# Attention loop of a hybrid layer: ScalarE takes the exponentials of a step ahead of the copy of an older step

## The chip, the cores and the metric

The kernel runs on one core of a Trainium2 chip. The metric is the device time of one execution in microseconds. Engines are named PE (TensorE, matrix multiplies and transposes), PEld (its weight loads), DVE (VectorE), ACT (ScalarE), POOL (GpSimd) and SP (SyncE, which issues most transfers).

## The reference, cut to what matters

One layer is computed for 128 context tokens and 512 latent tokens, with shared weights: a modulated norm, an input projection, windowed attention beside a gated spatial mixer, an output projection, and a mixture of 32 experts with two experts per token. The part that the change touches is the attention. Latent queries attend in one softmax to a window of neighbours and to all context keys, with a learned sink per head:

```
s_loc = jnp.einsum('bqhgd,bmhd->bhgqm', q_blk, k_loc) * SCALE
s_loc = jnp.where(valid, s_loc, NEG_INF)
s_ctx = jnp.einsum('bqhgd,bchd->bhgqc', q_blk, k_ctx) * SCALE
p = _sink_softmax(jnp.concatenate([s_loc, s_ctx], axis=-1), sink)
return (jnp.einsum('bhgqm,bmhd->bqhgd', p[..., :3 * BLOCK], v_loc)
        + jnp.einsum('bhgqc,bchd->bqhgd', p[..., 3 * BLOCK:], v_ctx))
```

## The kernel before, in words

The kernel has a program for each engine, written by hand; an engine does its instructions in the order written and waits on semaphores. The tokens are five tiles of 128 (tile 0 is the context). The eight heads are four pairs of one head of each of two key groups. Attention is one loop over 20 steps t (NT = 20), tile t // 4, pair t % 4. A tile's scores are 1 block of 128 keys wide for tile 0, 3 blocks for tiles 1 and 4, and 4 blocks for tiles 2 and 3.

One step goes through four engines, and each engine's loop holds several steps at once:

- PE, `scores(t)` (line 698): the scores of both key groups, into PSUM banks 2 * (t % 2) + a.
- DVE, `row_max(t)` (lines 1174 to 1183): adds the mask, writes `probs`, takes the row's maximum, and makes `sink_arg`.
- ACT, `exps(t)` (lines 1552 and 1554): waits for `sink_arg`; one small exponential and two of the full width, with sums.
- DVE, `normalise(t)`, one step later; then POOL scales `probs` (line 1721) and raises `p_norm`.
- PE, `turn_p(t)`, three steps after `scores(t)` in the same loop: 128x128 transposes (helper at line 518) of group a = 0 and then a = 1 into bank 5 + u % 3 with u = 2 * t + a. From u = 3 on it waits until the copy of u - 3 has emptied the bank: `pt_even` counts the copies of ACT, `pt_odd` those of DVE.
- ACT, `p_out(t)` (line 1564), copies the bank of a = 0 to `p_t`; DVE's `p_out(t)` (line 1196) that of a = 1.
- PE, `values(m)` (line 723), for steps 2 * m and 2 * m + 1 together, when both copies of both are done; it stands at the end of PE's iterations t = 2 * m + 5. ACT's `values_out(m)` (line 1570) copies the result to `mix_t`.

So in PE's iteration t stand, in this order, `scores(t)`, the two halves of `turn_p(t - 3)`, and for odd t from 5 on `values`. The wait of the second half:

```
u = 2 * t + a
if u >= 3:
    pe.wait_ge(pt_odd if (u - 3) % 2 else pt_even, (u - 3) // 2 + 1)
```

For the second half of `turn_p(t - 3)` this is ACT's `p_out(t - 4)`. Near the end, PE's iteration 22 begins with `out_proj(0, 0)` (line 746). Behind the loop come the output projection, the router and the experts, whose weights arrive by transfers from SP's queue; the loads beyond the first three experts start only after the output projection.

Of the kernel before, what the change touches and what calls it, by code (L numbers as in the profile page):

```python
# [109 lines left out]
def hybrid_dit_step(  # L110
# [4 lines left out]
    with ExitStack() as ctx:  # L115
# [1349 lines left out]
        def _(act):  # L1465
# [77 lines left out]
            NT = TILES * PAIRS  # L1543
            MX, NM, SA, SUM, ES, DEN, INV = range(7)

            def width(t):
                i = t // PAIRS
                return P * (1 if i == 0 else 3 if i in (1, 4) else 4)

            def exps(t):  # L1550
                act.wait_ge(sink_arg, t + 1)
                act.activation(att_stats[:, ES, t, :], att_stats[:, SA, t, :], ACT.Exp)
                for a in range(KVH):
                    last = act.activation(probs[:, t % 4, a, 0:width(t)], probs[:, t % 4, a, 0:width(t)], ACT.Exp,
                                          bias=att_stats[:, NM, t, a:a + 1], scale=SCALE,
                                          accum_out=att_stats[:, SUM, t, a:a + 1])
                last.then_inc(exp_done, 1)

            def p_out(t):
                if t >= 4:  # L1560
                    act.wait_ge(pv_mm, t // 2 - 1)
                w = width(t)
                act.wait_ge(pt_tr, 2 * t + 1)
                act.copy(p_t[:, (t // 2) % 2, 0, 0:w // P, t % 2, :],
                         ps[:, 5 + (2 * t) % 3, 0:w].rearrange("p (x q) -> p x q", q=P)).then_inc(pt_even, 1)

            def values_out(m):
                act.wait_ge(pv_mm, m + 1)
                i, g = m // 2, 2 * (m % 2)
                act.copy(mix_t[:, g:g + 2, i * P:(i + 1) * P], ps[:, 4, 0:2 * P].rearrange("p (g q) -> p g q", q=P)).then_inc(pv_cp, 1)  # L1570

            for t in range(NT + 4):
                if 3 <= t < NT + 3:
                    p_out(t - 3)
                if t < NT:
                    exps(t)
                if t >= 5 and t % 2 == 1:
                    values_out((t - 5) // 2)

# [276 lines left out]
```

## Time and profile before

| what | value |
|---|---|
| median of 3 runs | 642.01 us (639.3 to 646.6) |
| the profiled execution | 639.3 us, span 637.4 us |
| PE busy | 539.1 us (85% of the span) |
| DVE, ACT, POOL busy | 182.9, 150.7, 175.4 us |
| attention loop | about 189.7 to 240.9 us |
| granted PE clock, mean | 0.954 of full speed |

The profile is of one execution. Times in it are counted from the start of its span. A row of a timeline merges equal instructions in a row; neighbouring PE rows overlap by some 0.07 us, since the end of a matmul is modelled with its tail. What stands in brackets behind a row is the idle time of the engine just before it, and what ended it.

### The profile page before, as it was taken

The numbers are of one execution on the slowest core, as the hardware profiler recorded it, in microseconds if no ns is written. First come the engines' busy times: TensorE is split into PE (matmuls) and PEld (weight loads), VectorE is DVE, ScalarE is ACT, GpSimd is POOL, SyncE is SP. The second block draws the span as 40 slices with busy tenths as digits, with TensorE's granted clock in tenths as the row PEclk, the third lists the DMA queues.
The fourth block names the chain that finished last, engine by engine and source line by source line (L and its number), as shares of the span: only waits on it lengthen the run. The fifth ranks groups of instructions, "written<-read, shape, count | busy, mean of one in ns | idle before, by whom it ended". The sixth has DMA issues, their size and how long they took to land.

```text
span 637.4 us, 10100 instructions
## 1 busy us (share of the span) xinstructions
PE 539.1 (85%) x3527; PEld 308.3 (48%) x3527; DVE 182.9 (29%) x572; ACT 150.7 (24%) x375; POOL 175.4 (28%) x242
## 2 busy tenths in 40 slices
PE   0689999999989999999997899899997878878700
PEld 0644684454575664555553465565653434434300
DVE  1311160001348871344466211111111101111026
ACT  2511031012127870322221111112111111111133
POOL 1100000014404441344444333243333223320214
PEclk9999999999997999999996999999999888999955
DMA  8999626070499602441194999999999999999278
GB/s 295 360 369 386 229 66 229 0 263 1 139 257 408 256 2 95 169 166 64 50 347 156 343 407 407 406 408 402 400 398 401 382 400 394 406 408 407 84 310 199
DMA packets 57091, 173.21 MB, mean 272 GB/s; under 512 B 5756, under 2 KB 7476, under 8 KB 56128
## 3 DMA queue, kind: packets, MB, share of 16 engines
q1 hardware_dynamic: 48512, 153.76, 63.9%
q0 software_dynamic: 7184, 15.70, 7.8%
q10 hardware_dynamic: 1328, 2.87, 1.1%
q8 instruction: 40, 0.66, 0.4%
q14 instruction: 27, 0.22, 0.1%
HBM read 163.75 MB, written 16.68 MB: 283 GB/s over the span
## 4 chain that ended last, share of the span: by engine, by line
PE 54%; DMA 35%; DVE 4%; SPq 2%; issue 2%; ACT 1%; POOL 1%; POOLq 0%; ACTq 0%; DVEq 0%
DMA ring<-in_w_down_dram 15%; PE ps L746 11%; PE ps L639 11%; PE ps L518 7%; PE ps L596 5%; DMA w_6d<-in_w_down_dram 5%; PE ps L893 4%; PE ps L537 4%; DMA ring<-in_w_mod_dram 3%; PE ps L621 3%; PE ps L698 3%; DMA w_7d<-in_w_down_dram 3%; DMA w<-in_w_down_dram 3%; PE ps L723 2%; DMA ring<-in_w_up_dram 2%
## 5 line engine op out<-in xcount | busy, mean ns | idle before, releaser
L893 PE MATMUL ps<-ring,xt 128*64 128x256 f32 x704 | 83.6, 391 | 15.4 <-DMA ring<-in_w_up_dram 10.4
L893 PEld LDWEIGHTS ps<-ring,xt 128*64 128x64 f32 x704 | 55.4, 140 | 49.7 <-DMA ring<-in_w_up_dram 16.6
L639 PE MATMUL ps<-ring,h_t 128*128 128x512 f32 x160 | 69.5, 593 | 0.0
L1407 DVE TENSOR_TENSOR hid<-act_g,ps 128x128 f32<-128x128 f32 x32 | 9.2, 288 | 195.7 <-ACT act_g L1635 195.7
L893 PE MATMUL ps<-w,xt 128*64 128x256 f32 x416 | 50.9, 400 | 9.9 <-DMA w<-in_w_up_dram 7.9
L746 PE MATMUL ps<-ring,mix_t 128*128 128x512 f32 x120 | 53.6, 596 | 0.0
L1762 POOL DMA_INDIRECT expert_results<-y_sb,idx_out x32 | 32.7, 1021 | 60.3 <-ACT y_sb L1649 51.0
L893 PEld LDWEIGHTS ps<-w,xt 128*64 128x64 f32 x416 | 33.6, 144 | 31.6 <-DMA w<-in_w_up_dram 12.2
L639 PEld LDWEIGHTS ps<-ring,h_t 128*128 128x128 f32 x160 | 30.1, 190 | 36.8 <-issue 36.8
L1693 POOL TENSOR_TENSOR gm_stats<-gm_stats,half_pow 128x8 f32<-128x8 f32 x5 | 9.7, 1941 | 124.4 <-DVE gm_stats L1129 124.4
L1753 POOL DMA_INDIRECT xg<-h_rows,idx_in x32 | 33.4, 1043 | 28.2 <-POOL idx_in L1751 22.7
L1635 ACT ACTIVATE act_g<-ps 128x128 f32<-128x128 f32 x32 | 8.9, 278 | 135.1 <-PE ps L893 135.1
L901 PE MATMUL ps<-ring,hid_t 128*64 128x512 f32 x160 | 38.7, 605 | 1.4 <-ACT hid_t L1645 1.4
L596 PE MATMUL ps<-ring,h_t 128*128 128x512 f32 x80 | 35.2, 596 | 2.2 <-issue 2.2
L746 PEld LDWEIGHTS ps<-ring,mix_t 128*128 128x128 f32 x120 | 22.2, 190 | 25.8 <-issue 25.7
L1649 ACT COPY y_sb<-ps 128x512 f32<-128x512 f32 x32 | 18.8, 586 | 66.6 <-PE ps L901 66.6
L1721 POOL TENSOR_SCALAR probs<-probs,att_stats 128x384 f32<-128x384 f32 (+2 forms) x40 | 22.9, 586 | 42.0 <-DVE att_stats L1188 42.0
L537 PE MATMUL ps<-ring,cond 128*32 128x128 f32 x768 | 25.1, 286 | 8.2 <-DMA ring<-in_w_mod_dram 6.7
L1693 POOL TENSOR_TENSOR stats<-stats,half_pow 128x1 f32<-128x1 f32 (+1 forms) x16 | 13.0, 812 | 56.8 <-DVE stats L1232 39.7
L537 PEld LDWEIGHTS ps<-ring,cond 128*32 128x32 f32 x768 | 22.0, 115 | 12.4 <-issue 12.1
L1751 POOL COPY idx_in<-src_row 128x1 uint32<-128x1 uint32 x29 | 6.6, 228 | 72.6 <-PE ps L518 72.6
L596 PEld LDWEIGHTS ps<-ring,h_t 128*128 128x128 f32 x80 | 14.9, 190 | 20.3 <-issue 20.3
(242 smaller groups left out, 728.4 us busy)
## 6 DMA issues: line engine op xcount, KB each, us to landing
ring<-in_w_mod_dram SPq DMA_DIRECT2D x12, 2048.0 KB, 15.3
ring<-in_w_gate_dram SPq DMA_DIRECT2D x20, 1024.0 KB, 9.4
ring<-in_w_up_dram SPq DMA_DIRECT2D x20, 1024.0 KB, 14.2
ring<-in_w_down_dram SPq DMA_DIRECT2D x20, 1024.0 KB, 16.4
w<-in_w_gate_dram SPq DMA_DIRECT2D x12, 1024.0 KB, 8.3
w<-in_w_up_dram SPq DMA_DIRECT2D x12, 1024.0 KB, 13.5
y_back<-expert_results SPq DMA_DIRECT2D x5, 1024.0 KB, 9.0
ring<-in_w_in_dram SPq DMA_DIRECT2D x2, 2048.0 KB, 18.7
```

Of the source, the lines that this page charges most:

```text
L518: return pe.matmul(out, in_, ident[0:n_in, 0:n_in], is_transpose=True, start=True, stop=True)
L537: last = pe.matmul(ps[32 * g:32 * g + 32, b % 2, 0:P], cond[:, k, :], w[:, k, g * P:(g + 1) * P], start=(k == 0), stop=(k == KC - 1))
L596: last = pe.matmul(ps[:, 3 + i, 0:ATT], h_t[:, k, i * P:(i + 1) * P], w_q[:, k, :], start=(k == 0), stop=(k == KC - 1))
L621: last = pe.matmul(ps[:, i % 2, 0:2 * KVW], h_t[:, k, i * P:(i + 1) * P], w_kv[:, k, :], start=(k == 0), stop=(k == KC - 1))
L639: last = pe.matmul(ps[:, 4 + u % 4, :], h_t[:, k, i * P:(i + 1) * P], w[:, k, :], start=(k == 0), stop=(k == KC - 1))
L746: last = pe.matmul(ps[:, 2 * (i % 2) + hh, :], mix_t[:, k, i * P:(i + 1) * P], rhs, start=(k == 0), stop=(k == KC - 1))
L893: last = pe.matmul(bank[fh * SLOT:(fh + 1) * SLOT, 0:FE].rearrange("p (a f) -> p a f", a=2), x_t[:, k % 4, (k // 4) * SLOT:(k // 4 + 1) * ...
L901: last = pe.matmul(bank[ch * SLOT:(ch + 1) * SLOT, :], h[:, fh * SLOT:(fh + 1) * SLOT], w[:, fh, ch * 512:(ch + 1) * 512], start=(fh == 0) ...
L1693: pool.tensor_tensor(dst, src, half_pow[:, 0:n], ALU.pow).then_inc(done, 1)
L1721: last = pool.tensor_scalar(p, p, att_stats[:, INV, t, a:a + 1], 1.0, ALU.mult, ALU.mult)
L1753: pool.indirect_dma_start(xg[:, j, :], None, h2_halves, bass.IndirectOffsetOnAxis(ap=idx_in[:, j, 0:1], axis=0), bounds_check=2 * TILES * ...
L1762: pool.indirect_dma_start(y_halves, bass.IndirectOffsetOnAxis(ap=idx_out[:, c, 0:1], axis=0), y_buf(e), None, bounds_check=2 * TOPK * TILE ...
```

## The change

In ACT's attention loop the call of `exps(t)` moves ahead of the call of `p_out(t - 3)`. Nothing else is changed.

```diff
             for t in range(NT + 4):
+                if t < NT:
+                    exps(t)
                 if 3 <= t < NT + 3:
                     p_out(t - 3)
-                if t < NT:
-                    exps(t)
                 if t >= 5 and t % 2 == 1:
                     values_out((t - 5) // 2)
```

On ACT's queue, before, around steps 14 and 15 (COPY p_t is `p_out`, here of steps 11, 12 and 13; the pair L1552 and L1554 is `exps`, of 14 and 15; COPY mix_t is `values_out` of 5):

```order
L1564 COPY p_t<-ps 128x4x128 [waits pt_tr,pv_mm]
L1552 ACTIVATE att_stats<-att_stats 128x2 [waits sink_arg]
L1554 ACTIVATE probs,att_stats<-probs,att_stats 128x512 x2
L1564 COPY p_t<-ps 128x4x128 [waits pt_tr,pv_mm]
L1552 ACTIVATE att_stats<-att_stats 128x2 [waits sink_arg]
L1554 ACTIVATE probs,att_stats<-probs,att_stats 128x512 x2
L1570 COPY mix_t<-ps 128x2x128 [waits pv_mm]
L1564 COPY p_t<-ps 128x4x128 [waits pt_tr,pv_mm]
```

And the same steps of ACT after the change:

```order
L1552 ACTIVATE att_stats<-att_stats 128x2 [waits sink_arg]
L1554 ACTIVATE probs,att_stats<-probs,att_stats 128x512 x2
L1564 COPY p_t<-ps 128x4x128 [waits pt_tr,pv_mm]
L1552 ACTIVATE att_stats<-att_stats 128x2 [waits sink_arg]
L1554 ACTIVATE probs,att_stats<-probs,att_stats 128x512 x2
L1564 COPY p_t<-ps 128x4x128 [waits pt_tr,pv_mm]
L1570 COPY mix_t<-ps 128x2x128 [waits pv_mm]
```

The copy of step 11 stood ahead of the exponentials of step 14 and now stands behind them; that of step 12 stood ahead of those of step 15 and now stands behind.

PE's queue is the same before and after. This is its iteration t = 15 and the start of the next: the scores of step 15, the two halves of `turn_p(12)`, of which the second waits for `pt_even`, `values(5)`, and the first of `scores(16)`:

```order
L698 MATMUL ps<-k_t,q_t 128x128 [waits masked]
L698 MATMUL ps<-k_t,q_t 128x128
L698 MATMUL ps<-k_t,q_t 128x256 x2
L518 MATMUL ps<-cst,probs 128x128 [waits pt_odd,p_norm]
L518 MATMUL ps<-cst,probs 128x128 x3
L518 MATMUL ps<-cst,probs 128x128 [waits pt_even]
L518 MATMUL ps<-cst,probs 128x128 x3
L723 MATMUL ps<-p_t,v_all 64x256 [waits pv_cp,pt_odd,pt_even]
L723 MATMUL ps<-p_t,v_all 64x256 x7
L698 MATMUL ps<-k_t,q_t 128x128 [waits masked]
```

Nothing moved here; these are the instructions that wait for the copies that moved on ACT. The queues of DVE, POOL and SP are the same too.

## Rows read from the trace of the kernel before

**Rows 1.** Page, the chain that ended last, shares of the span.

```profile
PE 54%; DMA 35%; DVE 4%; SPq 2%; issue 2%; ACT 1%; POOL 1%; POOLq 0%; ACTq 0%; DVEq 0%
```

**Rows 2.** Stretches: length, busy us of PE, PEld, DVE, ACT, POOL, granted clock, DMA.

```profile
190.00:202.00 12.00, 9.98 (x59) 6.28 (x57) 9.34 (x57) 8.12 (x36) 4.04 (x10) 0.72 1.02 401
198.00:200.00 2.00, 2.00 (x12) 0.69 (x10) 1.59 (x10) 1.35 (x7) 0.69 (x2) 0.50 1.02 408
220.00:226.00 6.00, 6.00 (x50) 3.78 (x48) 4.79 (x19) 4.47 (x14) 2.72 (x4) 1.00 0.17 71
396.00:404.00 8.00, 5.70 (x43) 2.95 (x41) 0.29 (x1) 1.13 (x3) 2.26 (x3) 1.00 1.03 404
```

**Rows 3.** Timeline of PE, steps 14 to 16: start, length, instruction.

```profile
221.56 1.09 PE L518 MATMUL ps<-cst,probs 128*128 128x128 f32 x8
222.58 1.14 PE L698 MATMUL ps<-k_t,q_t 64*128 64x128 f32 x8
223.65 1.09 PE L518 MATMUL ps<-cst,probs 128*128 128x128 f32 x8
224.68 1.95 PE L723 MATMUL ps<-p_t,v_all 128*64 128x256 f32 x16
226.56 0.93 PE L698 MATMUL ps<-k_t,q_t 64*128 64x128 f32 x8
```

**Rows 4.** Timeline of ACT, the copies and exponentials of the same steps.

```profile
222.31 0.59 ACT L1564 COPY p_t<-ps 128x512 f32<-128x512 f32 x1 [0.60 <-PE ps L518]
223.42 0.20 ACT L1552 ACTIVATE att_stats<-att_stats 128x2 f32<-128x2 f32 x1 [0.52 <-DVE att_stats L1183]
...
224.94 0.56 ACT L1564 COPY p_t<-ps 128x512 f32<-128x512 f32 x1
225.91 0.20 ACT L1552 ACTIVATE att_stats<-att_stats 128x2 f32<-128x2 f32 x1 [0.41 <-DVE att_stats L1183]
```

**Rows 5.** Waits from 190 to 250 us: us in total, times, longest.

```profile
ACT att_stats L1552 <- DVE att_stats L1183: 8.5, 17, 1.0
```

**Rows 6.** Timeline of ACT, the copy of step 17.

```profile
238.41 0.47 ACT L1564 COPY p_t<-ps 128x384 f32<-128x384 f32 x1
```

**Rows 7.** The chain that ended last: start, us, piece.

```profile
238.94 0.55 PE ps L518 x3
...
240.93 7.06 PE ps L746 x16
...
339.47 3.57 DMA xg<-h_rows,idx_in
```

**Rows 8.** Timeline of PE, transposes of iterations t = 5, 7, 9, 19.

```profile
198.25 0.69 PE L518 MATMUL ps<-cst,probs 128*128 128x128 f32 x2
...
202.24 0.88 PE L518 MATMUL ps<-cst,probs 128*128 128x128 f32 x6
...
206.66 0.88 PE L518 MATMUL ps<-cst,probs 128*128 128x128 f32 x6
...
234.93 0.88 PE L518 MATMUL ps<-cst,probs 128*128 128x128 f32 x6
```

**Rows 9.** Timeline of ACT, copies just behind the exponentials of steps 4, 6, 8, 18.

```profile
198.94 0.24 ACT L1564 COPY p_t<-ps 128x128 f32<-128x128 f32 x1
...
203.91 0.46 ACT L1564 COPY p_t<-ps 128x384 f32<-128x384 f32 x1
...
208.28 0.46 ACT L1564 COPY p_t<-ps 128x384 f32<-128x384 f32 x1
...
235.94 0.46 ACT L1564 COPY p_t<-ps 128x384 f32<-128x384 f32 x1
```

**Rows 10.** Timeline of PE, the value products of iterations t = 5 and 7.

```profile
198.87 1.12 PE L723 MATMUL ps<-p_t,v_all 128*64 128x256 f32 x4
...
203.13 0.65 PE L723 MATMUL ps<-p_t,v_all 128*64 128x256 f32 x4
```

**Rows 11.** Timeline of POOL, the scaling of step 13.

```profile
223.75 1.36 POOL L1721 TENSOR_SCALAR probs<-probs,att_stats 128x512 f32<-128x512 f32 x2 [2.23 <-DVE att_stats L1188]
```

## The prediction

> **What bounds the kernel now.** I read the chain that ended last first. Over the whole execution it is made of matmul work and, late, of weight loads [rows 1]. The edit touches only the attention loop, so the stage to read is 189 to 241 us. The table of stretches says that from 202 us on TensorE has no idle time there: 6.00 us busy of 6.00 in 220 to 226, at a granted clock of 1.00, while ScalarE is busy 4.47, VectorE 4.79 and GpSimd 2.72 [rows 2]. TensorE's own timeline gives the price of one pair of steps for a four-block tile, from start to start: scores(15) 1.07 us, turn_p(12) 1.03, values(5) 1.88, turn_p(11) 1.02, so 2 x 1.07 + 2 x 1.02 + 1.88 = 6.06 us per pair [rows 3]. Nothing stands between those rows; the loop is TensorE's work and nothing else. ScalarE has gaps in the same stretch: before its exponentials it waits for VectorE (0.52 us before step 14, 0.41 before step 15), and once for TensorE (0.60 us before p_out(11)) [rows 4].
>
> **What the edit does to ScalarE's queue.** In step t ScalarE now does exps(t) before p_out(t-3). No instruction is added or dropped. exps(t) cannot start earlier than its VectorE result: 17 exponentials of the 20 waited for exactly that, 8.5 us in all [rows 5], and each of those waits ends after the copy in front of it is done. So the gain on the exponentials is nil, or a few tenths where ScalarE was still copying. The loss is on the copy. p_out(t-3) used to follow exps(t-1) directly (with a short values_out between them in every second step); now it stands behind exps(t), which itself waits for the scores of step t. In the terms of the step before: p_out(t-4) used to run ahead of exps(t-1) and now runs behind it.
>
> **Who waits for that copy.** turn_p(t-3) fills two banks. Its second half goes to the bank that p_out(t-4) of ScalarE empties (three banks in turn), so it waits for that copy, and values() after it waits for the same one. Between scores(t-1) and this second half TensorE has only turn_p(t-4), scores(t) and the first half of turn_p(t-3): 1.02 + 1.07 + 0.51 = 2.60 us; when t is even, values stands in between too, 4.48 us. The route that the copy now takes is: scores(t-1) end, row_max, exps(t-1), copy, hand over to TensorE. Read for t - 1 = 14: the scores end near 221.63 (turn_p(11) starts at 221.56 [rows 3]), exps(14) starts at 223.42 and ScalarE is free for its next instruction at 224.94, where the copy p_out(12) starts today [rows 4]. The copy p_out(11) will start there: 224.94.
>
> **The hand-over** from such a copy to TensorE has one example in this trace. The copy p_out(17), at 238.41, lasts 0.47, so to 238.88 [rows 6]; the chain gives the three transposes behind it as a piece from 238.94 to 239.49 [rows 7], and three transposes take 0.40 (six take 0.88 with their tail, [rows 8]), so the first ran from about 239.09. Hand-over 0.2 us.
>
> **The stall of one pair.** Copy 0.56 + hand-over 0.20 after 224.94 gives 225.70. Today the second half of turn_p(12) starts at 223.65 + 0.55 = 224.20 [rows 3]. Stall at t = 15: 1.50 us, and everything behind it on TensorE moves by that. At t = 16 the copy p_out(12) stands behind exps(15), which starts at 225.91 as today and takes the same 1.52, so it is done at 227.43 + 0.76 = 228.2, while the shifted TensorE reaches its second half at 228.0 + 1.5 = 229.5: no stall. So one stall per odd t, from 5 to 19; they add up, as each shifts what comes after, the scores of the next even step too.
>
> **The eight stalls**, each as (start of the ScalarE copy behind exps(t-1) + copy + 0.20) less (start of turn_p(t-3) + half of it), from [rows 8, 9] for t = 5, 7, 9, 19 and from [rows 3, 4] for t = 15; t = 11, 13 and 17 are read from the same kind of rows. The copy's length is that of its own tile's width, a quarter us for one block (0.24, 0.26), 0.46 for three and 0.56 for four:
> t = 5: 198.94 + 0.24 + 0.20 - 198.60 = 0.78.
> t = 7: 203.91 + 0.26 + 0.20 - 202.68 = 1.69.
> t = 9: 208.28 + 0.46 + 0.20 - 207.10 = 1.84.
> t = 11, 13, 15: 1.61, 1.50, 1.50.
> t = 17: 1.23. t = 19: 235.94 + 0.56 + 0.20 - 235.37 = 1.33.
> Sum 11.5 us. Three small corrections. At t = 9 VectorE was 0.2 us late on a copy of its own, which the earlier stall takes away: -0.2. At the end of the loop p_out(17) still runs just behind turn_p(17)'s first half, and a 0.1 us wait is covered: -0.1. The stall at t = 5 lies where the granted clock is 0.50, the 1.2 GHz level (198 to 200, [rows 2]); if the clock rises at the same moment, 0.8 us of work moves from half to full speed and gives back 0.4; if it rises later by the stall, nothing; I take -0.2. Total **+11.0 us**. Four-block pairs would take 6.06 + 1.5 = 7.6 us.
>
> **What follows the loop.** out_proj(0,0) starts at the loop's end (240.93), and the chain then goes without a break through the output projection and the router to the first gather at 339.47 [rows 7]; the stream of expert weights, which sets the end, only starts behind that. Nothing in between waits for anything but that chain and constants loaded long before. So the shift passes to the end in full. The profiled execution (span 637.4, time 639.3) becomes 650.3. It is the fastest of the three runs; their median is 642.0, so the median becomes **653.0**.
>
> **Bounds.** The hand-over could be 0.1 instead of 0.2 and the halves of the transposes could start a little late: 8 x 0.15 less, +9.8. Upwards, the clock: the mean of 0.72 over the 12 us from 190 to 202 means about 6.7 us at 0.50 [rows 2]; if the stall of t = 5 makes the rise late by as long again, half of that is lost, 3.3, so +14. The three runs before spread from 639.3 to 646.6, which adds about 3 us to both sides.
>
> **Rivals.**
> (a) *TensorE's clock falls in the stalls.* The trace has the same work at both levels: four value products take 1.12 us at 0.50 and 0.65 at 1.00 [rows 10], a ratio of 1.7. A pair at half clock costs about 6.06 x 1.75 = 10.6; then the copy comes in time and the stall is gone, so the extra over 7.6 is 3.0 per pair, eight pairs at most 24 us. Half of it: 12 more, 665 us. Against it speaks the expert stage, where TensorE is busy only 5.70 us of 8 (71%) and holds 1.00 [rows 2], less than the 6.06 of 7.6 us (80%) here. The Trainium skill, "TensorE: Matmul & The Clock Gate", section "A second HAM failure mode: psum-queue depth-cycling", describes this case: small idle times between groups of matmuls that cycle through PSUM banks make the clock go back and forth. By that rule the time would be this rival's, by the row the forecast's. Chance 0.06.
> (b) *Part of the delay is covered.* If exps(t-1) starts earlier than I read, or the second half of the transposes need not wait, the stall per pair falls under 0.7 us and the sum under 6.4: some 646 us. It decides at 2.6 us from scores(t-1) to the copied bank; the rows give 4.1. Chance 0.11.
> (c) *Not slower: the softmax route was the hidden bound.* With the exponentials first they no longer stand behind a copy that waits for transposes (0.60 us before p_out(11), [rows 4]), and normalise, GpSimd's scaling and turn_p follow sooner. It would pay only if turn_p waited for GpSimd. GpSimd ends step 13 at 223.75 + 1.36 = 225.11 [rows 11], and TensorE takes it behind scores(16) of 226.56: over 2 us of slack. TensorE has next to no idle time left after 202 us, so the most that could come back is that of 190 to 202, 12.00 - 9.98 = 2.0 us [rows 2]: 640. Chance 0.04 that the time is not above 642 or so, faster by 1% still less.
> (d) *The order is not what it says.* The built queue of ScalarE has the new order, and the other engines' queues are the same; only the waits at run time decide. No chance of its own.
>
> **How the numbers follow.** Forecast 653.0 with chance 0.79, (a) 665 with 0.06, (b) 646 with 0.11, (c) 640 with 0.04. About 1% (6.4 us) is what a measurement of this kernel can tell from no change. Slower by over 1%: the forecast and (a), and a little of (b) lies there while a little of the forecast lies below: 0.84. Within 1%: 0.13. Faster: 0.03. The range holds the forecast with both bounds and the runs' spread, 647 to 659; (a) and much of (b) and (c) lie outside, under 2 in 10.
>
> **What the profile after would show.** TensorE idle of about 1.5 us in every second transpose group of the attention loop, released by ScalarE's copy p_t; about eight such waits, 11 us in all. ScalarE's copy directly behind the exponentials, and exponentials that still wait for VectorE. The first output projection at about 252 instead of 240.9, the first gather at about 350.5 instead of 339.5. A granted clock of 1.00 from about 202 us on. I am wrong if the idle time lies before scores instead, if TensorE's busy time grows (the clock), or if the gather moves less than the projection.

## The result, and the profile after

The changed kernel takes 652.4 us (median of 6 runs, 652.0 to 654.0), the kernel before 642.3 us (6 runs, 639.3 to 646.6). The ratio is 1.0174, 95% interval 1.0145 to 1.0203: slower by 1.7%. The two medians differ by 10.0 us; 1.7% of the time before would be 11. Of the changed kernel 23 runs are on record in all, 651.1 to 658.2 us. The profiled execution takes 651.1 us with a span of 649.2, against 639.3 and 637.4 before. Its mean granted clock is 0.951.

The timeline of TensorE around steps 14 to 16, the stretch of [rows 3], now has a hole in every second group of transposes. The bracket names the copy that ended it:

```profile
228.75 1.09 PE L518 MATMUL ps<-cst,probs 128*128 128x128 f32 x8
229.77 1.14 PE L698 MATMUL ps<-k_t,q_t 64*128 64x128 f32 x8
230.84 0.66 PE L518 MATMUL ps<-cst,probs 128*128 128x128 f32 x4
232.74 0.66 PE L518 MATMUL ps<-cst,probs 128*128 128x128 f32 x4 [1.24 <-ACT p_t L1564]
233.32 1.95 PE L723 MATMUL ps<-p_t,v_all 128*64 128x256 f32 x16
235.20 0.93 PE L698 MATMUL ps<-k_t,q_t 64*128 64x128 f32 x8
```

turn_p(12) used to be one group of 8 records; it is now two groups of 4, with 1.24 us of idle time between them. From the start of its first half to the start of values(5) it takes 2.48 us (230.84 to 233.32), where [rows 3] had 1.03.

ScalarE in the same stretch, to be read against [rows 4]: exponentials of 14, copy of 11, exponentials of 15, copy of 12.

```profile
230.60 0.20 ACT L1552 ACTIVATE att_stats<-att_stats 128x2 f32<-128x2 f32 x1 [2.44 <-DVE att_stats L1183]
...
232.12 0.56 ACT L1564 COPY p_t<-ps 128x512 f32<-128x512 f32 x1
233.09 0.20 ACT L1552 ACTIVATE att_stats<-att_stats 128x2 f32<-128x2 f32 x1 [0.41 <-DVE att_stats L1183]
...
234.61 0.56 ACT L1564 COPY p_t<-ps 128x512 f32<-128x512 f32 x1
```

ScalarE waited 2.44 us for VectorE ahead of exps(14), with the copy that TensorE needs queued behind. Exponentials go no faster: 1.52 us from 230.60 to 232.12, and after them the copy ends at 232.68 and TensorE starts at 232.74.

The waits of the attention loop, in total, times and longest, name it in one line, which the kernel before did not have; ScalarE's own wait, 8.5 us in [rows 5], is 21.0:

```profile
ACT att_stats L1552 <- DVE att_stats L1183: 21.0, 18, 2.4
...
PE ps L518 <- ACT p_t L1564: 8.7, 8, 1.5
```

The stretches, with the columns of [rows 2]:

```profile
190.00:202.00 12.00, 9.49 (x46) 5.69 (x43) 8.26 (x53) 7.64 (x35) 4.04 (x10) 0.63 1.03 393
...
202.00:208.00 6.00, 5.17 (x36) 3.23 (x34) 4.39 (x19) 3.58 (x13) 2.29 (x4) 0.88 1.02 407
208.00:214.00 6.00, 4.54 (x37) 2.44 (x34) 4.16 (x18) 4.22 (x13) 2.50 (x4) 1.00 1.03 410
220.00:226.00 6.00, 4.76 (x38) 2.94 (x36) 4.34 (x18) 3.32 (x11) 1.60 (x4) 1.00 0.29 115
```

TensorE is busy 4.76 us of 6 where it was 6.00, at a clock of 1.00. The clock rose later than before: 0.88 in 202 to 208.

The chain, against [rows 7]: the first output projection and the first gather.

```profile
251.92 7.06 PE ps L746 x16
...
350.39 3.61 DMA xg<-h_rows,idx_in
```

They came at 240.93 and 339.47, so the loop's end moved by 10.99 us and the gather by 10.92. The span grew by 11.8. The 0.9 us between is in the expert stage; its length from the first gather to the reading back of the results is 271.3 us here and 270.1 before, and 270.8 to 273.8 in the nine experiments whose code there is the same, so a difference of that size needs no cause in the change.

In what follows "the loop" is the time from the first row of scores to the first row of the output projection on TensorE: before 189.67 to 240.86, 51.19 us; after 189.42 to 251.85, 62.43 us, so +11.24.

### The profile page after: what moved, and what is told of

It is laid out like the page before. It is cut to its first block, busy times and chain, and to the rows that moved or that the text cites. A ratio compares the mean times of both kernels' runs of the same rounds, so it can differ in the third digit from the quotient of the medians.

```text
span 649.2 us, 10100 instructions
## 1 busy us (share of the span) xinstructions
PE 543.6 (84%) x3527; PEld 309.5 (48%) x3527; DVE 183.4 (28%) x572; ACT 150.6 (23%) x375; POOL 175.4 (27%) x242
## 4 chain that ended last, share of the span: by engine, by line
PE 53%; DMA 32%; DVE 6%; ACT 3%; issue 2%; SPq 2%; POOL 0%; POOLq 0%; ACTq 0%; DVEq 0%
DMA ring<-in_w_down_dram 15%; PE ps L746 11%; PE ps L639 11%; PE ps L893 6%; PE ps L518 5%; PE ps L596 5%; DMA w_6d<-in_w_down_dram 5%; PE ps L537 4%; DMA ring<-in_w_mod_dram 3%; PE ps L621 3%; DMA w_7d<-in_w_down_dram 3%; PE ps L901 3%; DMA w<-in_w_down_dram 2%; PE ps L723 2%; DMA ring<-in_w_up_dram 2%
## 5 line engine op out<-in xcount | busy, mean ns | idle before, releaser
L893 PE MATMUL ps<-ring,xt 128*64 128x256 f32 x704 | 86.4, 400 | 12.9 <-DMA ring<-in_w_up_dram 7.9
L893 PEld LDWEIGHTS ps<-ring,xt 128*64 128x64 f32 x704 | 56.9, 144 | 48.3 <-issue 16.1
L639 PEld LDWEIGHTS ps<-ring,h_t 128*128 128x128 f32 x160 | 30.1, 190 | 36.8 <-issue 36.8
L518 PE MATMUL ps<-cst,probs 128*128 128x128 f32 x120 | 20.2, 295 | 9.8 <-ACT p_t L1564 8.7
```

What stands on the lines that cost most here:

```text
L518: return pe.matmul(out, in_, ident[0:n_in, 0:n_in], is_transpose=True, start=True, stop=True)
L639: last = pe.matmul(ps[:, 4 + u % 4, :], h_t[:, k, i * P:(i + 1) * P], w[:, k, :], start=(k == 0), stop=(k == KC - 1))
L893: last = pe.matmul(bank[fh * SLOT:(fh + 1) * SLOT, 0:FE].rearrange("p (a f) -> p a f", a=2), x_t[:, k % 4, (k // 4) * SLOT:(k // 4 + 1) * ...
```

## The experiments

The bank theory: TensorE's second half of turn_p(t-3) needs the bank that ScalarE's copy p_out(t-4) empties, and that copy now waits behind exps(t-1). Rivals: the delayed copy costs a little in every step; or the clock makes the loss. All ratios are to the kernel before on the same chip.

**Only the odd steps of ScalarE in the new order.**

```diff
+                first = t % 2 == 1
+                if first and t < NT:
+                    exps(t)
                 if 3 <= t < NT + 3:
                     p_out(t - 3)
-                if t < NT:
+                if not first and t < NT:
                     exps(t)
```

> The exponentials go ahead of the copy only in ScalarE's odd steps; even steps keep the old order. Bank theory (TensorE's second half of turn_p(t-3) at odd t waits for the copy p_out(t-4), which stands behind exps(t-1) of an even step): all eight stalls are gone, the time is that of the kernel before within 1 us, the first output projection starts at about 240.9 us. Rival, the copy's delay costs in every step (values and turn_p alike): about half of the loss, +5.5 us.

Measured: ratio 1.0030 (1.0007 to 1.0054), loop 53.46 us, +2.3. TensorE has idle time ended by the copy twice, at places where the changed kernel has none:

```profile
207.29 0.55 PE L518 MATMUL ps<-cst,probs 128*128 128x128 f32 x3 [0.76 <-ACT p_t L1564]
...
241.41 1.20 PE L518 MATMUL ps<-cst,probs 128*128 128x128 f32 x9 [0.51 <-ACT p_t L1564]
```

The eight stalls are gone, so the bulk of the theory stands, and "half of the loss" falls. But the expectation of no cost was wrong. These are turn_p(5) at t = 8, ahead of which stands a values product of one block (0.58 us) instead of 1.88, and turn_p(17) at t = 20, ahead of which there are no scores. Three smaller waits, at t = 10, 12 and 16, show only on the weight loads (PEld), since the idle time is under the modelled tail of the matmul ahead:

```profile
212.72 0.31 PEld L518 LDWEIGHTS ps<-cst,probs 128*128 128x128 f32 x3 [0.26 <-ACT p_t L1564]
...
218.49 0.42 PEld L518 LDWEIGHTS ps<-cst,probs 128*128 128x128 f32 x4 [0.27 <-ACT p_t L1564]
...
230.59 0.42 PEld L518 LDWEIGHTS ps<-cst,probs 128*128 128x128 f32 x4 [0.20 <-ACT p_t L1564]
```

From the start of a group of transposes to the start of what follows it, less the same before, the five places cost 0.98, 0.24, 0.25, 0.18 and 0.49 us, 2.1 in all, which is nearly the whole of the 2.3.

**Only the even steps** (the same edit with `first = t % 2 == 0`).

> The exponentials go ahead of the copy only in the even steps. Bank theory: the full loss of the change, +10 to +11 us against the kernel before, eight waits of TensorE on ScalarE's copy p_t as in the changed kernel. Rival, loss in every step: about half, +5.5 us.

Measured: ratio 1.0187 (1.0152 to 1.0222), loop 190.53 to 252.96, 62.43 us, the same as the changed kernel's. Its waits:

```profile
PE ps L518 <- ACT p_t L1564: 8.9, 8, 1.5
```

So the whole loss comes from the even steps.

**The copy between the two wide exponentials.**

```diff
                 for a in range(KVH):
+                    if a == 1 and t >= 3:
+                        p_out(t - 3)
                     last = act.activation(probs[:, t % 4, a, 0:width(t)], ...
```

> The copy stands between the two wide exponentials of a step instead of behind both. Bank theory: each stall is shorter by one exponential (0.60 us at 3 blocks, 0.70 at 4), so the stalls fall from 0.78, 0.97, 1.57, 1.57, 1.45, 1.45, 1.19, 1.31 to about 0.2, 0.9, 0.9, 0.9, 0.75, 0.75, 0.6, 0.7, sum 5.7, and +5 to +6.5 us in the time. Rival, the clock of TensorE makes the loss: a loss near the full one as long as there are stalls at all, +9 or more.

Measured: ratio 1.0083 (1.0064 to 1.0102), loop 190.08 to 246.57, 56.49 us, +5.3. Its waits and, of the eight, that of t = 15:

```profile
PE ps L518 <- ACT p_t L1566: 4.2, 7, 0.8
```

```profile
228.66 0.66 PE L518 MATMUL ps<-cst,probs 128*128 128x128 f32 x4 [0.54 <-ACT p_t L1566]
```

The idle time of a four-block step falls from 1.24 to 0.54 us, by 0.70, one exponential. The loss follows the length of what stands ahead of the copy, and the +9 or more of the clock rival did not appear.

**All steps but step 4.** (`first = t != 4`)

> The changed order in all steps but step 4, so that TensorE has no stall at t = 5, where its clock is at the 1.2 GHz level. If that stall is what made the clock rise some 3 us later in the changed kernel (cost 1.1 us of slower matmuls), the clock is up by about 200.5 us again; then 0.8 (the stall) and 1.1 are saved and the stall at t = 7 grows from 0.97 to about 1.7: +9.9 us instead of +11.0 at the start of the output projection. If the clock rises late anyway: 0.8 saved or less, +10.2 or more, with the clock at 0.88 or so between 202 and 208 us.

Measured: ratio 1.0153 (1.0136 to 1.0170), loop 190.06 to 251.09, 61.03 us, +9.84, with the clock early again:

```profile
190.00:202.00 12.00, 9.72 (x53) 6.03 (x53) 9.39 (x59) 8.34 (x35) 4.05 (x10) 0.72 1.03 391
202.00:208.00 6.00, 5.03 (x39) 3.19 (x40) 4.53 (x20) 3.65 (x14) 2.29 (x4) 1.00 1.02 408
```

The total and the clock came as expected, the split did not: the wait at t = 7 is 0.97 us in its bracket (0.83 in the changed kernel), not 1.7, and a new one of 0.23 stands at t = 6. The copy p_out(2) waits behind exps(5) and the values product of one block gives it too little cover, the same short cover as in the odd-first kernel. Counted from the start of scores(6) to the start of values(1), the two waits together cost 1.42 us over the kernel before.

**Odd steps but 7 and 19**, to see whether those two waits belonged to their copies. (`first = t % 2 == 1 and t not in (7, 19)`) The 0.90 and 0.65 us below are the 0.76 and 0.51 of the brackets, counted without the modelled tail of the row ahead.

> As the odd-first kernel, but steps 7 and 19 keep the old order. If its two waits (0.90 us at turn_p(5), which has only a one-block values product ahead of it, and 0.65 us at turn_p(17), which has no scores ahead of it) belong to the copies behind exps(7) and exps(19), both are gone and the stretch from the first scores to the output projection is that of the kernel before, 51.2 us, with time within 1 us of it. If the odd steps cost something of their own, the waits move elsewhere and 1 us or more remains.

Measured: ratio 1.0036 (1.0016 to 1.0056), loop 188.95 to 241.18, 52.23 us, +1.0.

```profile
200.72 0.33 PE L518 MATMUL ps<-cst,probs 128*128 128x128 f32 x1 [0.52 <-ACT p_t L1564]
...
210.53 0.55 PE L518 MATMUL ps<-cst,probs 128*128 128x128 f32 x3 [0.49 <-ACT p_t L1564]
```

The two waits are gone as expected and two others stand, at t = 6 and t = 10; they lie behind exps(5) and exps(9). With a small one at t = 16 (0.21 us on the weight loads) they cost 0.74, 0.71 and 0.18 us, more than the +1.0 of the loop: TensorE's clock, which fell 4.0 us into the loop and rose 10.8 us into it in the kernel before, fell at 3.0 and rose at 9.8 here, so the values and scores ahead of turn_p(3) took 0.4 us less. By this run alone odd steps could cost in general. What these places share is again a short values product ahead, of one block and of three (1.45 us).

**Odd steps 13, 15 and 17**, which have a four-block values product as cover. (`first = t in (13, 15, 17)`)

> The exponentials go ahead of the copy only in steps 13, 15 and 17. The bank theory with its slack counted out: the copy behind exps of an odd step is needed at the next even t, after turn_p, values, scores and half a turn_p. With a four-block values that is 1.02 + 1.88 + 1.07 + 0.51 = 4.5 us (4.3 for step 17) against a route of 4.1 (3.7); with the short values of the first two tiles (0.6 or 1.45) it is 2.9 to 3.7 and stalls, as the two odd-first kernels had. So here no wait of TensorE on the copy p_t, and the loop is that of the kernel before, 51.2 us, within 0.2. If odd steps cost something in general, about 0.5 us each, 1.5 in all.

Measured: ratio 1.0005 (0.9979 to 1.0031). No idle time of a matmul in the loop ends with a copy p_t, but the weight loads of turn_p(13), at t = 16, wait for one:

```profile
229.05 0.42 PEld L518 LDWEIGHTS ps<-cst,probs 128*128 128x128 f32 x4 [0.21 <-ACT p_t L1564]
```

That group takes 0.18 us longer to the next scores than before. The expectation had counted 1.07 us for the scores ahead of it; scores(16) has three blocks and takes 0.85, so the cover was 4.3 us and not 4.5. Steps 13 and 17 cost nothing. The loop is 192.07 to 242.07, 50.00 us, shorter than 51.19, outside the 0.2 that was expected. The moved steps are not the reason, since they begin with 13: in this execution TensorE's clock stood at the 1.2 GHz level for 3.4 us of the loop's start instead of 6.8, with the mean over 190 to 202 at 0.86 instead of 0.72. With the cover counted out step by step the bank theory told which steps cost and which don't, but for the 0.2 us at t = 16.

**The clock.** Two kernels fill TensorE's idle time at the loop's start with matmuls into bank 4, which is not in use there:

```diff
             for t in range(NT + 4):
                 ...
+                if t in (1, 3):
+                    for _ in range(t):
+                        pe.matmul(ps[:, 4, :], ident, mix_t[:, PAIRS, 0:512], start=True, stop=True)
                 if 3 <= t < NT + 3:
                     turn_p(t - 3)
```

On the kernel before:

> The kernel before with four idle-filling 128x512 matmuls on TensorE (one in iteration 1, three in iteration 3 of the attention loop, into a bank that is not in use), which leave the result alone. If idle time before 194 us is what takes TensorE's clock down to the 1.2 GHz level until 200.5 us, the granted clock stays near 1.00 and the loop is some 2 to 3 us shorter (48.5 to 49 us), faster than the kernel before by 0.3 to 0.5%. If the clock falls anyway: no gain, or up to 0.3 us of loss.

Measured: ratio 0.9991 (0.9973 to 1.0010), loop 188.80 to 239.26, 50.46 us, -0.7. The loop was expected at 48.5 to 49 us. The clock stays at 1.00 in every stretch from 190 us on, but the filling takes longer than the gap it fills: from the first scores to the first transposes it is 5.85 us instead of 4.18. From those transposes to the end of the loop it is 44.61 instead of 47.01, so the clock was worth 2.4 us, of which the filling took 1.7.

```profile
191.97 2.84 PE L773 MATMUL ps<-mix_t,cst 128*128 128x512 f32 x6
194.65 0.38 PE L518 MATMUL ps<-cst,probs 128*128 128x128 f32 x2
194.96 0.92 PE L698 MATMUL ps<-k_t,q_t 64*128 64x256 f32 x8
```

A 128x512 matmul in f32 stands as two records of 0.43 us, 0.87 in all. The scores behind take 0.92 where they took 1.65 at half clock.

On the changed kernel:

> The changed kernel with the same four matmuls. If the clock is the only other part of the loss, the loop is at full clock, the stall at t = 5 grows (from 0.78 to about 1.3) and that at t = 7 to about 1.6, all others stay, sum about 11.7 us; since the full clock saves about 4 us of slow work, the loop falls from 62.4 to about 60 us. The number of waits on the copy p_t stays eight.

Measured: ratio 1.0208 (1.0175 to 1.0240), loop 189.11 to 252.45, 63.34 us, longer and not shorter. The clock is at 1.00 throughout, and still:

```profile
193.50 0.49 PE L698 MATMUL ps<-k_t,q_t 64*128 64x128 f32 x4 [1.98 <-DVE att_stats L1177]
...
200.96 0.33 PE L518 MATMUL ps<-cst,probs 128*128 128x128 f32 x1 [1.64 <-ACT p_t L1567]
205.84 0.55 PE L518 MATMUL ps<-cst,probs 128*128 128x128 f32 x3 [1.42 <-ACT p_t L1567]
```

The number of waits is eight as expected, and the first two have grown (0.52 to 1.64, 0.83 to 1.42) because TensorE reaches its second halves sooner. The prize was not collected: the filling is too long, as in the kernel before, and this execution has an idle time of 1.98 us at its start. The bracket names VectorE, but a first weight load of the same scores already stands at 191.46, so VectorE had released them by then:

```profile
191.46 0.18 PEld L698 LDWEIGHTS ps<-k_t,q_t 64*128 64x128 f32 x1
193.50 0.30 PEld L698 LDWEIGHTS ps<-k_t,q_t 64*128 64x128 f32 x3 [1.87 <-issue]
```

The same place has 0.22 us in the filled kernel before; what held TensorE here is open. Behind it the two filled kernels compare cleanly: from the first transposes to the end of the loop it is 55.85 us here and 44.61 there, +11.24, as much as without the filling. So the clock is not the loss: at full clock the loss is as large.

The same filling with half the columns (`[:, 4, 0:256]`) on the kernel before:

> The kernel before with the same idle-filling matmuls as in the warmed one, but 256 columns instead of 512, so that they end before TensorE has real work again (0.43 us each instead of 0.87). If the clock stays up with them, the 1.4 us by which the long ones delayed the transposes are saved too, and the loop is about 49 to 49.5 us (51.2 before, 50.5 with the long ones), 0.3% faster than the kernel before. If they are too little to keep the clock up: 51.2 us, clock 0.50 around 196 us.

Measured: loop 191.41 to 240.87, 49.46 us, -1.7, the clock at 1.00:

```profile
190.00:202.00 12.00, 9.73 (x71) 6.75 (x71) 9.96 (x61) 9.26 (x36) 3.78 (x10) 1.00 1.04 367
```

The loop is as short as expected, but the time is 642.6 against 643.8 us, ratio 0.9986 (0.9964 to 1.0007). It has the lowest ratio of all these kernels, but the interval includes no change, as that of the longer filling does.

## Why the prediction was right, step by step

**The bound and the waiter: right.** TensorE had no idle time in the loop, ScalarE did; the exponentials still wait for VectorE; eight waits on the copy p_t, one in each odd iteration from 5 to 19. The even-first kernel shows that they come from the even steps alone. The moved copy is waited for twice at odd t: by the second half of the transposes, for its bank, and by values behind it, for the data (values(5) reads what p_out(11) copies). At even t, as at t = 8 of the odd-first kernel, there is no values product and the bank alone makes the wait.

**The sizes.** Measured from the start of the transposes to the start of values, less the same before:

| t | 5 | 7 | 9 | 11 | 13 | 15 | 17 | 19 | sum |
|---|---|---|---|---|---|---|---|---|---|
| predicted | 0.78 | 1.69 | 1.84 | 1.61 | 1.50 | 1.50 | 1.23 | 1.33 | 11.5 |
| measured | 0.78 | 0.97 | 1.57 | 1.57 | 1.45 | 1.45 | 1.19 | 1.31 | 10.3 |

**The hand-over: mis-sized.** 0.20 us was read from one example; the copy that ends at 232.68 releases a transpose at 232.74, so it is 0.06. The example has the same: its piece starts at 238.94, 0.06 behind the copy, and the prediction took 0.40 off the piece's end instead. Against it, two groups of transposes cost some 0.07 to 0.1 us more than one until values starts: 232.74 to 233.32 is 0.58 where half a turn_p is 0.51. The two errors nearly cancel from t = 11 on. The 0.2 us taken off at t = 9 for VectorE's lateness accounts for most of the difference there.

**The clock term: wrong in sign.** It stood with -0.2. The clock rose about 3 us later (at 0.50 for 10.2 us instead of 6.8): the mean of 190 to 202 fell from 0.72 to 0.63, and 202 to 208 from 1.00 to 0.88. From scores(6) to the start of turn_p(4) it took 3.39 us instead of 2.32 (200.46 to 203.85, before 199.92 to 202.24), +1.07. The same slowness gave ScalarE time and covered some 0.6 us of the stall at t = 7 (0.97, not 1.69; the other 0.1 is the hand-over), so the late rise cost 0.5 us net. The upper bound had 3.3 for a late rise; it left out that slow work runs in time that TensorE would else wait. With the short correction at the end (-0.16, from turn_p(17) to values(8)) the sum is 10.29 + 1.07 - 0.16 = 11.2, against 11.24 measured and 11.0 predicted. So the total is right partly because two misses offset each other: the stalls were smaller than their sum, the clock dearer. The kernel with all steps but step 4 has the clock early again and a loop 1.40 us shorter: 0.78 is the stall at t = 5, and the other 0.62 is that VectorE gets the scores of step 6 sooner, 1.08 us after their start instead of 1.70. That the stall at t = 5 delayed the rise fits the traces but isn't shown: the clock stood low for 10.2 us in the two kernels with an idle time of 0.52 us there (changed, even-first) and for 6.8 us in the five without (before, odd-first, copy between, all but step 4, odd but 7 and 19), but for 3.4 in the kernel with steps 13, 15 and 17, whose code up to there is that of the kernel before.

**What follows the loop: right.** 10.99 us at the loop's end, 10.92 at the first gather.

**The rivals.** (a) The clock did not fall in the stalls: 1.00 in 208 to 214 and 220 to 226 with TensorE busy 4.54 and 4.76 us of 6. The Trainium skill, "TensorE: Matmul & The Clock Gate", section "A second HAM failure mode: psum-queue depth-cycling", has small idle times between groups of matmuls, in a bf16 kernel with 512 columns that cycles through PSUM banks, make the clock go back and forth. In this f32 loop, which cycles through three PSUM banks with holes of 0.8 to 1.5 us, the trace does not agree once the clock is up. (b) The only cover was the 0.6 us of the slow clock at t = 7. (Eight stalls of 0.7 us would also be 5.6 us and not the 6.4 that the prediction gives.) (c) Nothing came back from the softmax route: from the first scores to the start of turn_p(2) it is 8.59 us, before 8.58. The claim "at even t no stall" held under the condition that the prediction used for t = 16: the stalls of the odd iterations had already delayed TensorE. Without them, and with a values product of one or three blocks as cover, an odd step costs 0.2 to 1.0 us, and at t = 16 it costs 0.2 even with four blocks.

Left open: the idle time of 1.98 us at the start of the filled changed kernel, and what sets how long the clock stays low. A fourth bank for the transposes was not tried; with four-block tiles the eight banks are all taken. It would not take the wait away, as values waits for the same copy: in the rows above values(5) could start at 232.74 at the earliest instead of 233.32, an estimated 0.6 of the 1.45 us.

## What to carry to other kernels

When an instruction is moved on an engine that has idle time, ask which engine without idle time is waiting for what now stands behind it: here 1.5 us of exponentials, and the wait for their input, went ahead of a half-microsecond copy, and the full engine paid. Add up the route of the released buffer against the work that its waiter has in between, for each kind of iteration, since a part of the cover can be much shorter with narrow tiles (here 0.58 us of values instead of 1.88). And an engine's early result is worth nothing if the thing that it waits for is not earlier too.

## What the runs showed of the hardware

- In the eight kernels without filling, TensorE's clock went to the 1.2 GHz level 3.0 to 4.4 us after the start of the loop, around some 2 us of idle time in several pieces (in the kernel before at 193.6 us, inside the idle time that ended at 193.85), and rose in fully busy work. It stayed low for 6.8 us in five of them, 10.2 in two and 3.4 in one, whose code there is that of the kernel before. With four matmuls of 128x256 in the idle time it stayed at 1.00.
- Filled with 128x512 matmuls, the loop of the kernel before took 2.4 us less behind its first transposes (44.61 instead of 47.01), which is what the low level costs there, as far as two executions show it.
- At 1.00, seven holes of 0.8 to 1.5 us in the changed kernel, and one of 1.98 us in the filled changed kernel, did nothing to the clock.
- From the end of a ScalarE copy to the start of the transpose that waits for its bank: 0.05 to 0.06 us. Waits of 0.20 to 0.27 us did not show as idle time of the matmuls, only as idle time of the weight loads.
